# Moving squares, low halves and scalings from GpSimd to ScalarE and VectorE, and splitting a bias as a 128x32 tile

## The chip, the cores and the metric

The program runs on all 8 cores of one Trainium2 chip at once, each core with its own share of the work and without exchange between the cores. A core has TensorE (PE: matrix products and transposes), VectorE (DVE), ScalarE (ACT), GpSimd (POOL), SyncE (SP, which issues most transfers) and sixteen DMA engines. The metric is the device time of the slowest core in microseconds. The kernel before takes 560.38 us in the median of 3 runs (559.14 to 579.6).

## The reference

One step of a decoder with two layers in float32: a Mamba-2 mixer and an MLP, then a gating mixer and an MLP, each with a norm ahead of it and its result added to x. There is a prompt of 512 positions and a group of 8 samples. Cut to what the change touches:

```python
def mamba2_mixer(h, ..., norm_g, w_out):
    ...
    y = y.reshape(b, l, D_INNER) * jax.nn.silu(z)
    yg = y.astype(jnp.float32).reshape(b, l, SSD_GROUPS, D_INNER // SSD_GROUPS)
    yg = yg * lax.rsqrt(jnp.mean(yg * yg, axis=-1, keepdims=True) + RMS_EPS)
    y = (yg.reshape(b, l, D_INNER) * norm_g).astype(h.dtype)
    return y @ w_out, new_conv, new_ssm

def chunk_mlp_mixer(h, chunk_len, pos, w_in, b_in, v_g, w_s, b_s, w_out):
    gz = jax.nn.gelu(h @ w_in + b_in, approximate=False)
    u = gz[..., :CM_WIDTH]
    v = rmsnorm(gz[..., CM_WIDTH:], v_g)
    mask = np.tril(np.ones((chunk_len, chunk_len), dtype=bool))
    w = jnp.where(mask, w_s[:, pos][:, :, pos], 0)
    vc = v.reshape(b, n, chunk_len, CM_GROUPS, CM_GROUP_DIM)
    s = jnp.einsum('gts,bnsgd->bntgd', w, vc) + b_s[:, pos].T[:, :, None]
    out = u * s.reshape(b, l, CM_WIDTH).astype(u.dtype)
    return out @ w_out, v

def squared_relu_mlp(h, w_up, w_down):
    a = jax.nn.relu(h @ w_up)
    return (a * a) @ w_down
```

## The kernel before

**Blocks.** All large weights come in 120 blocks of 1 MB (128 partitions x 2048 numbers), numbered in the order of their use: 0 to 23 the input projection of the first mixer (8 groups of heads, three blocks each), 24 to 31 its output projection (`B_OUT` = 24), 32 to 63 the first MLP (`B_MLP0` = 32), 64 to 87 the gating mixer (`B_CM` = 64), 88 to 119 the second MLP (`B_MLP1` = 88). A float32 product is made of pieces: a block is split into a high half (a rounded copy) and a low half (block minus high half), the left operand likewise, and TensorE adds three products, high by high, high by low and low by high (L563). In this text "low 32" is the low half of block 32.

**One block's way.** SyncE fetches it (L433) into one of eleven places. ScalarE's `prepare` makes the high half with a Copy (L953). VectorE's `prepare` makes the low half with a subtraction (L1213), or GpSimd does, in `make_low` (L444), for the blocks in `POOL_LOWS`: 26, 28, 30, 32, 33, 56, 60, 65 and 89. TensorE uses the halves (L563). Split halves have three places, later four, and ScalarE waits before it writes into one until TensorE has used the block that was there.

**Places of raw blocks.** Seven places form a ring. Four more (`EXTRA`) lie in memory that the first mixer gives back: the eighth holds block 31, the others 32 then 41, 37 then 46, and 38 then 47. SyncE issues a transfer when both halves of the block that was in its place are made; for 37 and 38 it waits instead for the last group's gate (L1371, `yz_done` at 8). SyncE works through the blocks in order, so one that waits holds back all behind it.

**Order on the engines.** There is no scheduler: each engine runs its instructions in the order in which the code writes them, and waits on semaphores. `prepare(n)` makes all halves up to block n that this engine has not made yet, so its calls say where in an engine's order a block's work stands. On VectorE, around the end of the first mixer, stand the inputs of the last group's scan (L1308 and below; L1321 is one small product of it), `gate_y` (L1365, L1371: the gate times y), `norm_y` (L1375, L1379: the root's inverse and two scalings), `y_low` (L1384), `states` (L1349, L1355: the state handed out) and, in `add_products`, the sum x + product (L1452), from which the next norm starts.

**GpSimd's part.** In the first mixer it prepares masks and moves states (L447 to L501). Then it sends out `conv_rows` (L503), makes lows 26, 28, 30, 32 and 33, sends the last state (L510) and goes on to the MLP: the 16 squares of the two MLPs (`squares`, L460), one for each chunk of 512 hidden columns, behind ScalarE's Relu (L1139) and ahead of TensorE's transposes (L835), of which ScalarE copies the high half (L1117). Between them it clears and fetches the bias rows (L513, L516), fetches the mixing matrices and v's gain (L530, L531) and makes lows 56 and 60. In the gating mixer it makes low 65, multiplies the mixing matrices by the mask (L535) and scales v by its gain (L543) and by its norm (L548); in front of the second MLP it makes low 89.

**The bias.** The gating mixer adds `b_in` (two halves of 2048) with a small matrix product in `bias_columns`. Its right operand has three rows on partitions 0, 32 and 64: the high part, the low part and the high part again. Each row comes from HBM as it is (L516), ScalarE rounds 65 partitions of it (L1131) and VectorE subtracts on one partition (L1483), 2048 numbers long, for each half.

Of the kernel before, what the change touches and what calls it, by code (L numbers as in the profile page):

```python
# [120 lines left out]

def program(nc):
# [25 lines left out]
    with ctx:  # L148
# [292 lines left out]
        def _(pool):  # L441
# [69 lines left out]
            def bias_rows(i):  # L511

                nc.gpsimd.memset(b_rows[i], 0.0).then_inc(b_cleared, 1)  # L513
                pool.wait_ge(b_cleared, i + 1)
                for row in B_ROWS:
                    pool.dma_start(b_rows[i][row:row + 1, :], b_cm_in[1 - i:2 - i, :]).then_inc(b_landed[i], 16)  # L516

            squares(0, 0, 0, 2)

            pool.wait_ge(ylo_done, GROUPS)  # L520
            pool.wait_ge(st_stored[0], 16 * GROUPS // 2)
            pool.wait_ge(st_stored[1], 16 * GROUPS // 2)
            bias_rows(0)
            squares(0, 0, 2, 4)
# [9 lines left out]
            pool.wait_ge(wmix_landed, 16)  # L534
            nc.gpsimd.tensor_tensor(wmix[:, :, :], wmix[:, :, :], mask[:, :].unsqueeze(1).broadcast_to([P, GROUPS, P]), ALU.mult)\  # L535
              .then_inc(wmix_done, 1)

            pool.wait_ge(vg_landed, 16)
            for i in range(4):

                pool.wait_ge(vss_done, i + 1)
                part = gv[:, 0, i * 512:(i + 1) * 512]
                nc.gpsimd.tensor_tensor(part, part, vg[:, 0, i * 512:(i + 1) * 512], ALU.mult).then_inc(v_gained, 1)  # L543
            pool.wait_ge(vr_done, 1)
            pool.wait_ge(v_gained, 4)
            for i in range(4):
                part = gv[:, 0, i * 512:(i + 1) * 512]
                nc.gpsimd.tensor_scalar(part, part, rstd[:, 12:13], None, ALU.mult).then_inc(v_done, 1)  # L548
# [390 lines left out]
        def _(act_e):  # L939
# [180 lines left out]
            def mlp(base, n, j0):  # L1120
                prepare(base + 1)
                norm(n, base + 2)
                for c in range(FC):
# [525 lines left out]
```

## Time and profile before

| what | us |
|---|---|
| median of 3 runs (559.14 to 579.6) | 560.38 |
| the profiled execution, device time | 561.25 |
| its span on the slowest core (core 5) | 559.5 |
| spans of the eight cores | 553.3 to 559.5 |
| PE busy in the span | 523.0 (93%) |
| PEld, TensorE's weight loads | 434.2 (78%) |
| DVE busy | 461.4 (82%) |
| ACT busy | 391.1 (70%) |
| POOL busy | 152.3 (27%) |

The profile shows one execution on its slowest core. All times are counted from the start of the span. A group's busy time is the sum of its instructions; "idle" or "waits" is the time in which an engine stood still ahead of an instruction, with the instruction that released it. The granted clock is the share of TensorE's full clock that it got. A share of busy time over the whole span mixes stages with different limits, so stretches of the span are told apart below. The device time is 1.75 us above the span, which is what lies around it.

### The profile page before, as it was taken

The page shows a single profiled execution, that of the slowest core. Times are in us where ns is not written, and L with a number is a line of the kernel's source. Part 1 is how long each engine was busy: PE and PEld are TensorE (multiplying, and loading weights), DVE is VectorE, ACT ScalarE, POOL GpSimd, SP SyncE. Part 2 cuts the span into 40 slices and gives each one's busy share as a digit, 9 for nine tenths or more (in the row PEclk, how much of TensorE's full clock was granted, in tenths as well). Part 3 has the DMA queues.
Part 4 walks back from the last instruction along what each step waited for, and adds up shares of the span by engine and source line. Part 5 has one row for each costly group of instructions (what it writes and reads, how often), then busy time and mean ns, then how long its engine had stood idle before and what let it go on. Part 6 is the DMA issues. An engine that isn't in the chain of part 4 may idle for free.

```text
span 559.5 us, 7222 instructions; the slowest of 8 cores (553.3 to 559.5 us)
## 1 busy us (share of the span) xinstructions
PE 523.0 (93%) x2700; PEld 434.2 (78%) x2700; DVE 461.4 (82%) x544; ACT 391.1 (70%) x438; POOL 152.3 (27%) x95
## 2 busy tenths in 40 slices
PE   3999999999999999988699999889999999999895
PEld 3789788989888888876478887677778877878774
DVE  2767899888888889888789988988779869988764
ACT  5765666767575848495488788648997788776672
POOL 1211010202020202057726335533393033012220
PEclk9999999999999999999899999989999999999999
DMA  8995252626162626298879999999999999999941
GB/s 211 350 342 209 75 188 77 195 73 211 56 233 59 218 70 204 78 306 289 279 247 290 336 319 318 339 340 307 302 327 331 338 334 318 331 337 339 337 171 39
DMA packets 21523, 135.98 MB, mean 243 GB/s; under 512 B 3024, under 2 KB 3792, under 8 KB 6128
## 3 DMA queue, kind: packets, MB, share of 16 engines
q1 hardware_dynamic: 19440, 129.00, 70.2%
q0 software_dynamic: 2048, 6.51, 3.5%
q8 instruction: 22, 0.36, 0.3%
q14 instruction: 13, 0.11, 0.1%
HBM read 132.72 MB, written 2.79 MB: 242 GB/s over the span
## 4 chain that ended last, share of the span: by engine, by line
PE 51%; issue 20%; DVE 10%; ACT 10%; POOL 8%; DMA 1%; SPq 0%; ACTq 0%; POOLq 0%; DVEq 0%
PE ps L563 38%; POOL arena L460 4%; ACT w_hi L953 4%; DVE w_lo L1213 4%; POOL arena L548 2%; PE ps L697 2%; PE ps L660 2%; DMA arena<-x_in 1%; ACT h L953 1%; PE ps L688 1%; DVE arena L1379 1%; DVE h L1213 1%; PE ps L716 1%; DVE arena L1349 1%; PE ps L719 1%
## 5 line engine op out<-in xcount | busy, mean ns | idle before, releaser
L1213 DVE TENSOR_TENSOR w_lo<-w_raw,w_hi 128x2048 fp32r<-128x2048 f32 (+1 forms) x83 | 197.5, 2386 | 31.8 <-ACT w_hi L953 31.1
L563 PE MATMUL ps<-w_hi,h 128*128 128x512 f32 (+1 forms) x656 | 198.1, 376 | 9.3 <-DVE h L1470 8.8
L953 ACT ACTIVATE w_hi<-w_raw 128x2048 fp32r<-128x2048 f32 (+1 forms) x91 | 172.5, 1903 | 23.6 <-DMA w_raw<-w_blocks 15.2
L563 PEld LDWEIGHTS ps<-w_hi,h 128*128 128x128 f32 x656 | 120.2, 189 | 35.4 <-DVE h L1470 12.6
L563 PE MATMUL ps<-w_lo,h 128*128 128x512 f32 (+1 forms) x328 | 121.7, 371 | 0.0
L563 PE MATMUL ps<-h,w_hi 128*128 128x512 f32 x368 | 115.5, 395 | 0.0
L563 PEld LDWEIGHTS ps<-h,w_hi 128*128 128x128 f32 x368 | 68.1, 188 | 13.4
L563 PE MATMUL ps<-h,w_lo 128*128 128x512 f32 x184 | 71.7, 390 | 0.0
L563 PEld LDWEIGHTS ps<-w_lo,h 128*128 128x128 f32 x328 | 62.1, 189 | 9.9
L460 POOL TENSOR_TENSOR arena<-arena 128x512 f32<-128x512 f32 x16 | 38.5, 2404 | 108.9 <-ACT arena L1139 108.9
L563 PE MATMUL ps<-h 128*128 128x512 f32 x264 | 66.6, 399 | 0.5 <-DVE h L1213 0.5
L1213 DVE TENSOR_TENSOR h<-w_raw,h 128x2048 fp32r<-128x2048 f32 x22 | 54.5, 2479 | 10.3 <-ACT h L953 10.1
L444 POOL TENSOR_TENSOR w_lo<-w_raw,w_hi 128x2048 fp32r<-128x2048 f32 x8 | 43.0, 5380 | 50.6 <-ACT w_hi L953 50.6
L563 PEld LDWEIGHTS ps<-h 128*128 128x128 f32 x264 | 48.2, 188 | 10.6 <-DVE h L1213 1.0
L1293 DVE SCALAR_TENSOR_TENSOR arena<-ps,feat_sb,arena 128x511 f32<-128x511 f32 (+2 forms) x72 | 53.6, 745 | 1.7
L953 ACT ACTIVATE h<-w_raw 128x2048 fp32r<-128x2048 f32 x22 | 42.1, 1913 | 4.1 <-DMA w_raw<-w_blocks 2.8
L563 PEld LDWEIGHTS ps<-h,w_lo 128*128 128x128 f32 x184 | 34.5, 188 | 7.4
L494 POOL DMA_DIRECT2D arena<-hstate x8 | 4.6, 578 | 125.5 <-DVE arena L1349 125.5
L1012 ACT ACTIVATE arena<-ps,feat_sb 128x512 f32<-128x512 f32 x24 | 18.7, 778 | 24.2 <-PE ps L563 19.7
L1117 ACT ACTIVATE h<-ps 128x512 fp32r<-128x512 f32 x20 | 11.9, 598 | 22.2 <-PE ps L835 22.1
L450 POOL TENSOR_TENSOR yT_hi<-mask_sb,arena 128x512 fp32r<-128x512 f32 x8 | 9.3, 1156 | 65.7 <-PE ps L689 48.8
L1074 ACT ACTIVATE arena<-ps 128x256 f32<-128x256 f32 x8 | 3.1, 385 | 26.8 <-PE ps L563 26.8
(210 smaller groups left out, 711.1 us busy)
## 6 DMA issues: line engine op xcount, KB each, us to landing
w_raw<-w_blocks SPq DMA_DIRECT2D x112, 1024.0 KB, 11.1
arena<-w_blocks SPq DMA_DIRECT2D x7, 1024.0 KB, 5.6
arena<-hstate POOLq DMA_DIRECT2D x8, 256.0 KB, 3.1
st_out<-arena POOLq DMA_DIRECT2D x8, 256.0 KB, 3.0
arena<-x_in SPq DMA_DIRECT2D x3, 512.0 KB, 6.1
w_raw<-w_blocks SPq DMA_DIRECT2D x2, 512.0 KB, 11.7
arena<-vg POOLq DMA_DIRECT2D x1, 1024.0 KB, 14.6
x<-x_in SPq DMA_DIRECT2D x1, 512.0 KB, 8.9
```

Of the source, the lines that this page charges most:

```text
L444: nc.gpsimd.tensor_tensor(low(b), raw(b), high(b).bitcast(F32), ALU.subtract).then_inc(pool_lo_done, 1)
L450: nc.gpsimd.tensor_tensor(a_masked[i], mask[:, :].unsqueeze(1).broadcast_to([P, HPG, CH]), a_parts[:, i, HPG * g:HPG * g + HPG].unsqueeze( ...
L460: nc.gpsimd.tensor_tensor(a_tokm[:, (j0 + c) % 2, :], a_relu[:, c % 2, :], a_relu[:, c % 2, :], ALU.mult)\
L548: nc.gpsimd.tensor_scalar(part, part, rstd[:, 12:13], None, ALU.mult).then_inc(v_done, 1)
L563: mm = pe.matmul(out, left[a], right[b], start=first and n == 0, stop=last and n == 2)
L660: pe.matmul(ps[:, bank, 0:2 * (TS - t0)].rearrange("p (a t) -> p a t", a=2), w[0][:, k, P:2 * P], h[:, :, k, t0:TS], start=k == 0, stop=False)
L697: pe.matmul(ps[:, B_BTR, GD:2 * GD], b_tok[:, c, :], xdt[:, c, :], start=c == 0, stop=c == NC - 2)
L953: nc.scalar.activation(high(b)[:, cols], raw(b)[:, cols], ACT.Copy).then_inc(hi_done, 1)
L1012: nc.scalar.activation(act_tile(g, i), src, ACT.Identity, bias=feat[:, c0 + 4:c0 + 5], scale=feat[:, c0 + 3:c0 + 4]).then_inc(tap0_done, 1)
L1117: nc.scalar.activation(aT(h_hi, j), ps[:, TR + j % 2, :].rearrange("p (k t) -> p k t", t=CH), ACT.Copy)\
L1213: nc.vector.tensor_tensor(low(b)[:, cols], raw(b)[:, cols], high(b)[:, cols].bitcast(F32), ALU.subtract).then_inc(lo_done, 1)
L1293: nc.vector.scalar_tensor_tensor(out=dst, in0=src, scalar=feat[:, c0 + tap:c0 + tap + 1], in1=dst, op0=ALU.mult, op1=ALU.add).then_inc(tap ...
```

## The change

- `POOL_LOWS` shrinks to blocks 33, 65 and 89. Lows 26, 28, 30, 32, 56 and 60 are made by VectorE's `prepare`.
- In VectorE's order `prepare(B_OUT + 5)` between the last group's gate and its norm becomes `prepare(B_OUT + 6)`.
- The 16 squares become a Square of ScalarE right behind each Relu. GpSimd's `squares` goes.
- The bias comes as one 128x32 tile, both halves one under the other, into the memory of `conv_rows`. ScalarE rounds it and VectorE subtracts, 128x32 each. GpSimd clears the operand's partitions, and six transfers of 64 pieces of 128 bytes place the parts in their rows. `bias_columns` waits for these transfers.
- The mask product of the mixing matrices and the scaling of v go to VectorE, where gain and norm are one instruction for each 512 columns.
- On GpSimd the last state's transfer and the bias transfer stand ahead of low 33.

```diff
-POOL_DOWNS = (5, 6)
-POOL_LOWS = (B_OUT + 2, B_OUT + 4, B_OUT + 6, B_MLP0, B_MLP0 + 1,
-             *(place(MLP_ORDER, B_MLP0, "down", c, 0) for c in POOL_DOWNS), B_CM + 1, B_MLP1 + 1)
+POOL_LOWS = (B_MLP0 + 1, B_CM + 1, B_MLP1 + 1)
...
-            def squares(done, j0, c0, c1):
-
-                for c in range(c0, c1):
-                    pool.wait_ge(relu_done, done + c + 1)
-                    if j0 + c >= 2:
-                        pool.wait_ge(a_tr, j0 + c - 1)
-                    nc.gpsimd.tensor_tensor(a_tokm[:, (j0 + c) % 2, :], a_relu[:, c % 2, :], a_relu[:, c % 2, :], ALU.mult)\
-                      .then_inc(a_ready, 1)
-                    if j0 == 0 and c in POOL_DOWNS:
-                        make_low(place(MLP_ORDER, B_MLP0, "down", c, 0))
...
-            make_low(B_OUT + 2)
-            make_low(B_OUT + 4)
-            make_low(B_OUT + 6)
-            make_low(B_MLP0)
-            make_low(B_MLP0 + 1)
             pool.wait_ge(st_add, GROUPS)
             pool.dma_start(st_out[GROUPS - 1], stage[:, (GROUPS - 1) % 2]).then_inc(st_stored[(GROUPS - 1) % 2], 16)
...
+            pool.wait_ge(conv_stored, 16)
+            pool.dma_start(b_cols, b_cm_in.rearrange("i (p j) -> (i p) j", j=32)).then_inc(b_landed, 16)
+
+            def bias_rows():
+
+                pool.wait_ge(w_used, W_OUT)
+                for i in range(2):
+                    nc.gpsimd.memset(b_parts[i].bitcast(F32), 0.0).then_inc(b_cleared, 1)
+                pool.wait_ge(b_cleared, 2)
+                pool.wait_ge(b_hi_done, 1)
+                pool.wait_ge(b_lo_done, 1)
+                for i in range(2):
+                    parts = slice(P // 2 * (1 - i), P // 2 * (2 - i))
+                    for row, src in zip(B_ROWS, (b_hi, b_lo, b_hi)):
+                        pool.dma_start(b_parts[i].bitcast(F32)[row:row + 1, :], src[parts, :]).then_inc(b_placed, 16)
+
+            make_low(B_MLP0 + 1)
             for turns in EXTRA:
                 pool.wait_ge(hi_done, turns[-1] + 1)
                 low_made(pool, turns[-1])
-            bias_rows(1)
-            squares(0, 0, 4, 5)
+            bias_rows()
             pool.dma_start(wmix[:, :, :], wmix_in).then_inc(wmix_landed, 16)
             pool.dma_start(vg[:, 0, :], vg_in[0].partition_broadcast(P)).then_inc(vg_landed, 16)
-            squares(0, 0, 5, FC)
             make_low(B_CM + 1)
...
-                    if n == 0 and c in (4, 5):
-
-                        act_e.wait_ge(b_landed[c - 4], 16 * len(B_ROWS))
-                        act_e.wait_ge(w_used, W_OUT)
-                        nc.scalar.activation(b_parts[c - 4], b_rows[c - 4], ACT.Copy).then_inc(b_hi_done, 1)
+                    if n == 0 and c == 1:
+
+                        act_e.wait_ge(b_landed, 16)
+                        nc.scalar.activation(b_hi.bitcast(F32R), b_cols, ACT.Copy).then_inc(b_hi_done, 1)
...
-                    if j0 + c >= 2:
-                        act_e.wait_ge(a_ready, j0 + c - 1)
                     nc.scalar.activation(a_relu[:, c % 2, :], ps[:, UP + c % 2, :], ACT.Relu, scale=rstd[:, 4 + n:5 + n])\
                       .then_inc(relu_done, 1)
+                    act_e.wait_ge(relu_done, (c if n == 0 else FC + c) + 1)
+                    if j0 + c >= 2:
+                        act_e.wait_ge(a_tr, j0 + c - 1)
+                    nc.scalar.activation(a_tokm[:, (j0 + c) % 2, :], a_relu[:, c % 2, :], ACT.Square).then_inc(a_ready, 1)
...
-            prepare(B_OUT + 5)
+            prepare(B_OUT + 6)
...
+            dve.wait_ge(wmix_landed, 16)
+            nc.vector.tensor_tensor(wmix[:, :, :], wmix[:, :, :], mask[:, :].unsqueeze(1).broadcast_to([P, GROUPS, P]), ALU.mult)\
+              .then_inc(wmix_done, 1)
...
+            def gain_v(i):
+                dve.wait_ge(vr_done, 1)
+                dve.wait_ge(vg_landed, 16)
+                part = gv[:, 0, i * 512:(i + 1) * 512]
+                nc.vector.scalar_tensor_tensor(out=part, in0=part, scalar=rstd[:, 12:13], in1=vg[:, 0, i * 512:(i + 1) * 512],
+                                               op0=ALU.mult, op1=ALU.mult).then_inc(v_done, 1)
```

VectorE's order at the end of the first mixer, before, from the last group's gate to the sum x + product (the `L1213` rows are lows 29 and 31, lows 28, 30 and 32 being GpSimd's):

```order
L1365 SCALAR_TENSOR_TENSOR arena<-arena,feat_sb,ps 128x128 x2
L1371 TENSOR_TENSOR arena<-arena,ps 128x256
L1213 TENSOR_TENSOR w_lo<-w_raw,w_hi 128x2048
L1375 RECIPROCAL arena<-arena 128x128
L1379 SCALAR_TENSOR_TENSOR arena<-arena,feat_sb 128x128 x2
L1384 TENSOR_TENSOR yT_lo<-arena,yT_hi 128x256
L1213 TENSOR_TENSOR h<-arena,h 128x2048
L1349 TENSOR_TENSOR arena<-arena 128x512
L1355 TENSOR_TENSOR arena<-arena,ps 128x512
L1452 TENSOR_TENSOR x<-x,ps 128x512
```

The same place now, on VectorE, where the line numbers are 31 smaller (`L1182` is the low half, `L1421` the sum):

```order
L1334 SCALAR_TENSOR_TENSOR arena<-arena,feat_sb,ps 128x128 x2
L1340 TENSOR_TENSOR arena<-arena,ps 128x256
L1182 TENSOR_TENSOR w_lo<-w_raw,w_hi 128x2048 x3
L1344 RECIPROCAL arena<-arena 128x128
L1348 SCALAR_TENSOR_TENSOR arena<-arena,feat_sb 128x128 x2
L1353 TENSOR_TENSOR yT_lo<-arena,yT_hi 128x256
L1182 TENSOR_TENSOR h<-arena,h 128x2048
L1318 TENSOR_TENSOR arena<-arena 128x512
L1324 TENSOR_TENSOR arena<-arena,ps 128x512
L1182 TENSOR_TENSOR w_lo<-arena,w_hi 128x2048
L1421 TENSOR_TENSOR x<-x,ps 128x512
```

Three lows (28, 29, 30) now stand between gate and norm where one stood, and low 32 stands ahead of the sum. Low 26 stands further ahead, in front of the last group's scan.

ScalarE's order in one chunk of the second MLP, before (`L953` is a block's high half, `L1139` the Relu, `L1117` the high half of the transposed squares):

```order
L953 ACTIVATE w_hi<-w_raw 128x2048
L1139 ACTIVATE arena<-ps,rstd 128x512
L953 ACTIVATE h<-w_raw 128x2048
L953 ACTIVATE w_hi<-w_raw 128x2048 x2
L1117 ACTIVATE h<-ps 128x512
```

The same chunk of ScalarE now (`L921`, `L1104` and `L1085` are these three):

```order
L921 ACTIVATE w_hi<-w_raw 128x2048
L1104 ACTIVATE arena<-ps,rstd 128x512
L1109 ACTIVATE arena<-arena 128x512
L921 ACTIVATE h<-w_raw 128x2048
L921 ACTIVATE w_hi<-w_raw 128x2048 x2
L1085 ACTIVATE h<-ps 128x512
```

The square (`L1109`) stands between the Relu and the next block's copy; nothing else of the chunk has moved.

## Rows read from the trace of the kernel before

**Rows 1.** Stretches: us, busy by engine (count), granted clock, DMA share, GB/s.

```profile
235.00:296.00 61.00, 51.77 (x260) 41.69 (x260) 51.10 (x50) 41.85 (x47) 33.67 (x11) 0.97 0.80 264
296.00:480.00 184.00, 177.26 (x798) 143.50 (x797) 158.42 (x104) 145.79 (x130) 74.48 (x35) 0.99 0.99 324
480.00:537.00 57.00, 54.19 (x242) 43.39 (x242) 46.53 (x24) 39.43 (x28) 11.13 (x5) 1.00 1.00 337
275.00:280.00 5.00, 5.00 (x22) 4.17 (x21) 1.91 (x5) 3.16 (x6) 3.19 (x2) 0.74 1.01 385
```

**Rows 2.** ScalarE's waits, 296 to 480 us: total us, times, longest.

```profile
ACT h L1117 <- PE ps L835: 18.7, 13, 5.1
```

**Rows 3.** ScalarE's waits, 480 to 545 us.

```profile
ACT w_hi L953 <- DMA w_raw<-w_blocks: 14.5, 14, 2.0
ACT h L953 <- DMA w_raw<-w_blocks: 2.8, 3, 1.3
```

**Rows 4.** SyncE's weight transfers (L433), 293 to 543 us.

```profile
L433 SPq DMA_DIRECT2D arena<-w_blocks x2: 328/328/328, 293.3 to 295.5; - x2
...
DMA to landing us min/median/max: 4.8/12.0/18.9
```

**Rows 5.** SyncE's timeline: start, us, engine, line, operation, count.

```profile
258.17 0.80 SPq L433 DMA_DIRECT2D arena<-w_blocks  x2
...
272.81 0.33 SPq L433 DMA_DIRECT2D arena<-w_blocks  x1
```

**Rows 6.** GpSimd's timeline: its five lows, 26, 28, 30, 32, 33.

```profile
242.57 4.58 POOL L444 TENSOR_TENSOR w_lo<-w_raw,w_hi 128x2048 fp32r<-128x2048 f32 x1 [2.16 <-ACT w_hi L953]
250.43 4.87 POOL L444 TENSOR_TENSOR w_lo<-w_raw,w_hi 128x2048 fp32r<-128x2048 f32 x1 [3.27 <-ACT w_hi L953]
258.05 6.72 POOL L444 TENSOR_TENSOR w_lo<-w_raw,w_hi 128x2048 fp32r<-128x2048 f32 x1 [2.75 <-ACT w_hi L953]
267.51 5.22 POOL L444 TENSOR_TENSOR w_lo<-arena,w_hi 128x2048 fp32r<-128x2048 f32 x1 [2.75 <-ACT w_hi L953]
272.69 5.00 POOL L444 TENSOR_TENSOR w_lo<-w_raw,w_hi 128x2048 fp32r<-128x2048 f32 x1
```

**Rows 7.** VectorE's timeline, 224 to 275 us.

```profile
224.67 0.61 DVE L1379 SCALAR_TENSOR_TENSOR arena<-arena,feat_sb 128x128 f32<-128x128 f32 x2
...
237.63 0.68 DVE L1349 TENSOR_TENSOR arena<-arena 128x512 f32<-128x512 f32 x1
...
244.90 2.54 DVE L1321 TENSOR_TENSOR arena<-arena 128x256 f32<-128x256 f32 x1
...
253.05 2.66 DVE L1379 SCALAR_TENSOR_TENSOR arena<-arena,feat_sb 128x128 f32<-128x128 f32 x2
...
257.72 0.42 DVE L1371 TENSOR_TENSOR arena<-arena,ps 128x256 f32<-128x256 f32 x1
258.06 2.28 DVE L1213 TENSOR_TENSOR w_lo<-w_raw,w_hi 128x2048 fp32r<-128x2048 f32 x1
260.69 0.95 DVE L1375 RECIPROCAL arena<-arena 128x128 f32<-128x128 f32 x1 [0.34 <-ACT arena L1048]
261.67 3.51 DVE L1379 SCALAR_TENSOR_TENSOR arena<-arena,feat_sb 128x128 f32<-128x128 f32 x2
...
268.21 5.07 DVE L1349 TENSOR_TENSOR arena<-arena 128x512 f32<-128x512 f32 x1
...
273.92 0.68 DVE L1452 TENSOR_TENSOR x<-x,ps 128x512 f32<-128x512 f32 x1
```

**Rows 8.** TensorE's timeline at the end of the last MLP.

```profile
544.66 0.66 PE L835 MATMUL ps<-ident,arena 128*128 128x128 f32 x4 [0.21 <-POOL arena L460]
```

**Rows 9.** Lines by form: line, count, busy us, mean ns, idle before.

```profile
L1131 ACT ACTIVATE yT_lo<-arena 65x2048 fp32r<-65x2048 f32 x1 | 1.9, 1912 | 0.0
...
L1165 ACT ACTIVATE arena<-arena 128x512 f32<-128x512 f32 x4 | 2.5, 635 | 0.1
...
L1213 DVE TENSOR_TENSOR w_lo<-w_raw,w_hi 128x2048 fp32r<-128x2048 f32 x82 | 196.3, 2400 | 31.7 <-ACT w_hi L953 31.1
```

More of the change, by code:

```diff
@@ L268, in program @@
         gated = a_tokm
-        b_rows = [part[0:B_ROWS[2] + 1, :] for part in (arena[:, u_at:u_at + CMW], gv[:, 0, :])]
+        b_cols, b_hi, b_lo = (conv_rows.rearrange("p a b -> p (a b)")[:, 32 * i:32 * i + 32] for i in range(3))
         b_parts = [part.rearrange("p k t -> p (k t)")[0:B_ROWS[2] + 1, :] for part in (yT_hi, yT_lo)]
@@ L327, in program @@
             sem("relu_done"), sem("a_ready"), sem("a_tr"), sem("a_hi_done"), sem("a_lo_done"))
-        vg_landed, gfin_landed, wmix_landed, b_landed = sem("vg_landed"), sem("gfin_landed"), sem("wmix_landed"), [sem("b_landed0"), sem("b_landed1")]
-        b_cleared, b_hi_done, b_lo_done = sem("b_cleared"), sem("b_hi_done"), sem("b_lo_done")
+        vg_landed, gfin_landed, wmix_landed, b_landed = sem("vg_landed"), sem("gfin_landed"), sem("wmix_landed"), sem("b_landed")
+        b_cleared, b_hi_done, b_lo_done, b_placed = sem("b_cleared"), sem("b_hi_done"), sem("b_lo_done"), sem("b_placed")
         wmix_done, gelu_done, vss_done, vsum_done, vroot_done, vr_done, v_done = (
@@ L336, in program @@
             sem("mix_mm"), sem("v_stored"), [sem("y_done0"), sem("y_done1")], sem("y_stored"))
-        gained, v_gained = sem("gained"), sem("v_gained")
+        gained = sem("gained")
         block = ctx.enter_context(nc.Block())
@@ L503, in _ @@
             pool.dma_start(conv_out, conv_rows[:, :, :]).then_inc(conv_stored, 16)
-            make_low(B_OUT + 2)
-            make_low(B_OUT + 4)
-            make_low(B_OUT + 6)
-            make_low(B_MLP0)
-            make_low(B_MLP0 + 1)
             pool.wait_ge(st_add, GROUPS)
             pool.dma_start(st_out[GROUPS - 1], stage[:, (GROUPS - 1) % 2]).then_inc(st_stored[(GROUPS - 1) % 2], 16)
[L511 to L524, printed above, removed]
+            pool.wait_ge(conv_stored, 16)
[12 more added lines that the diff above has]
+            make_low(B_MLP0 + 1)
             for turns in EXTRA:
@@ L527, in _ @@
                 low_made(pool, turns[-1])
-            bias_rows(1)
-            squares(0, 0, 4, 5)
+            bias_rows()
             pool.dma_start(wmix[:, :, :], wmix_in).then_inc(wmix_landed, 16)
             pool.dma_start(vg[:, 0, :], vg_in[0].partition_broadcast(P)).then_inc(vg_landed, 16)
-            squares(0, 0, 5, FC)
             make_low(B_CM + 1)
[L534 to L548, printed above, removed]
             pool.wait_ge(v_done, 4)
@@ L553, in _ @@
             pool.dma_start(gfin[:, 0, :], gfin_in[0].partition_broadcast(P)).then_inc(gfin_landed, 16)
-            squares(FC, FC + W_CM, 0, FC)
             pool.wait_ge(v_stored, 32)
-            pool.wait_ge(conv_stored, 16)
+            for parity in range(2):
+                pool.wait_ge(st_stored[parity], 16 * GROUPS // 2)
         @block.tensor
@@ L873, in bias_columns @@
                 half = 0 if kind == "v" else 1
-                pe.wait_ge(b_lo_done, 2)
+                pe.wait_ge(b_placed, 16 * 2 * len(B_ROWS))
                 pe.wait_ge(rows_done, 2)
@@ L1478, in mlp @@
                         a_low(j0 + c - 1)
-                    if n == 0 and c in (6, 7):
-                        half, row = c - 6, slice(B_ROWS[1], B_ROWS[1] + 1)
-                        dve.wait_ge(b_hi_done, half + 1)
-                        nc.vector.tensor_tensor(b_parts[half][row, :], b_rows[half][row, :], b_parts[half][row, :].bitcast(F32),
-                                                ALU.subtract).then_inc(b_lo_done, 1)
+                    if n == 0 and c == 1:
+                        dve.wait_ge(b_hi_done, 1)
+                        nc.vector.tensor_tensor(b_lo.bitcast(F32R), b_cols, b_hi, ALU.subtract).then_inc(b_lo_done, 1)
                     prepare(place(MLP_ORDER, base, "up", c, 1) + (AHEAD if c else 2))
@@ L1503, in _ @@
             nc.vector.reciprocal(rstd[:, 12:13], root[:, 12:13]).then_inc(vr_done, 1)
+            def gain_v(i):
[4 more added lines that the diff above has]
+                                               op0=ALU.mult, op1=ALU.mult).then_inc(v_done, 1)
+            for i in range(4):
+                gain_v(i)
             def gate(i, after):
```

## Prediction, made before the changed kernel had run

> **What bounds the kernel now.** A weight block (1 MB) is fetched by SyncE, copied by ScalarE into its high half, reduced by VectorE or GpSimd to its low half ("low n" for block n), and used by TensorE. I read the stretches of the span first [rows 1]. From 296 to 480 us the sixteen DMA engines are busy 0.99 of the time, from 480 to 537 all of it; from 235 to 296 only 0.80. TensorE is busy too (177.26 of 184, 54.19 of 57), so its busy time alone doesn't say who leads. The waits of ScalarE do, since it takes each block as it lands: from 296 to 480 its largest sum of waits, 18.7 us, is for TensorE's transposes [rows 2]; from 480 on it waits almost only for transfers, 14.5 and 2.8 us in 17 waits [rows 3]. The blocks thus land ahead of their use at first, and that lead is spent at 480. A block takes 12.0 us in the median from issue to landing, where 4.8 us is the least [rows 4]: several are always under way. So from 296 to 537 the weight stream runs without a gap, and three things alone can move the end: what is unused before 296 (20% of 61, 12.2 us), the 1% of 184 (1.8 us), and the tail behind the last landings.
>
> What holds the stream back before 296 is in SyncE's issues [rows 5]. Blocks 37 and 38 go out at 258.17, behind the gate of the last group (L1371, which ends at 258.14 [rows 7]). Block 41 goes out at 272.81, right after GpSimd has made low 32 (267.51 + 5.22 = 272.73 [rows 6]). Block 46, the first of the two issues that begin at 293.3 [rows 4], waits for low 37 on VectorE, at the end of a chain that runs through the addition to x (L1452) at 273.92. VectorE is late there because of GpSimd. L1349 takes 0.68 us at 237.63, but 5.07 us at 268.21: it starts while GpSimd makes low 32 and ends 0.55 us after that low does [rows 6, 7]. L1321 takes 2.54 us beside low 26; the two L1379 take 2.66 us beside low 28 and 3.51 us beside low 30. L1452, with one input in PSUM, takes its 0.68 us in the middle of low 33. A GpSimd low holds up any VectorE instruction with both inputs in SBUF until it is done.
>
> **The change part by part.** *Lows 26, 28, 30 and 32 go to VectorE.* There each costs 2.28 us (L1213 [rows 7]): 4 x 2.28 = 9.1 us more in its queue. GpSimd then makes none until low 33, and the stretched instructions shrink back. L1349 gives 5.07 - 0.68 = 4.4. The pair of L1379 took 0.61 us at 224.67 [rows 7], so 2.05 + 2.90 = 4.95 here; L1321, of L1371's size (0.42 [rows 7]), gives at most 2.1. That is 11.5 us back against 9.1, some 2.4 us in favour.
>
> The path gives the same. Low 26 comes ahead of L1321, the work around the two changes by +2.3 and -2.1, and the pair at 253.05 waits for a root from ScalarE as before; it ends 2.05 us earlier, of which I keep 1.9, as a copy of ScalarE may stand ahead of the root. The gate ends at 256.2 instead of 258.14. Then VectorE makes lows 28, 29 and 30 (three times 2.28) until 263.0; reciprocal and pair, 0.95 + 0.6, end at 264.6 instead of 265.18; y's parts and low 31 take 3.0 as now (265.18 to 268.21), L1349 and the sum behind it 0.7 each: 269.2 instead of 274.0. Low 32 now stands ahead of the addition, until 271.5. The addition thus starts at 271.5 instead of 273.92: 2.4 us earlier. TensorE waits longer for low 28 (258.5; GpSimd had it at 250.43 + 4.87 = 255.3 [rows 6]), but its 12 matmuls at 0.224 us (54.19 over 242 [rows 1]) and the sums behind them end near 261.8, before VectorE wants the root at 263.0. Low 33 stays on GpSimd and starts behind low 32, from 271.5 to about 276: nothing in VectorE's queue up to there has both inputs in SBUF.
>
> So the issues move: blocks 37 and 38 by -1.9, 41 by -1.3, 46 by -2.4 us. The stream behind them moves by 2.4, and by a little more where a square no longer stretches a low: 2.6. The upper end is 4: TensorE's clock stands at 0.74 from 275 to 280 after TensorE has waited [rows 1], between its two levels (2.4 and 1.2 GHz), and if it stays up there TensorE gets through the same work in 5 x 0.74 = 3.7 us, a further 1.3. The lower end is 1.3, block 41's.
>
> The Trainium skill ("Perfetto Trace Analysis", Optimizing Scalar/DVE Operations) says that GpSimd and VectorE share a read port, so that moving work between the two might not help. By that rule this part would be worth 0; the rows say 2.4, since a low holds the port for 4.6 to 6.7 us on GpSimd and 2.28 us on VectorE.
>
> *Sixteen squares go to ScalarE.* One costs 0.635 us there (L1165 [rows 9]), about 0.7 with its wait for the Relu, 16 x 0.7 = 11 us, against which two copies of bias rows go (L1131, 1.91 each [rows 9]). ScalarE's idle time hides it: 184 - 145.79 = 38 us and 57 - 39.43 = 17.6 us [rows 1]. Behind the Relu stands a block's copy, which from 480 on waits for its landing in any case. If the cover is gone it costs up to 11 - 3.8 = 7 us. The order of ScalarE has no table load at the squares. At the end of the last MLP TensorE waited 0.21 us for a square [rows 8]: that goes, 0.2.
>
> *Bias.* Two VectorE instructions on one partition of 2048 elements, each as long as a low, become one of 128x32, and the rows are placed by six transfers of 128-byte pieces. GpSimd issues them behind low 47, in the middle of the first MLP; their first reader, the bias product of the gating mixer, comes when that MLP and the next norm are done. No row shows such a transfer. Six issues of 0.33 to 0.80 us [rows 5] are 2 to 5 us of a queue that has nothing urgent behind it, and six times 8 KB are a twentieth of a block, which takes 1024 KB / 337 GB/s = 3.1 us [rows 1]: bounds 0 and +0.2, and I take 0. The transfers of the mixing weights and of v's gain move up behind it: the same bytes in the same stream, 0.
>
> *The rest on VectorE, beyond 296:* lows 56 and 60, the mask product (128x1024, half of 2.28) and the scaling of v (four of 128x512, 0.7 each): 4.6 + 1.2 + 2.8 = 8.6 us more, against the bias and the lows that GpSimd stretched. The stream hides it, as blocks are under way all the time. Bounds: -1.8 us, if all that is unused there goes, and +1.2, if the mask product delays an issue where few are under way. I take -0.3.
>
> Sum: -2.6 - 0.3 - 0.2 = -3.1 us. The profiled execution took 561.25 us (span 559.5), 0.87 above the median 560.38; the same sum on the median gives 557.3.
>
> **Rivals.** *Even exchange:* what the port gives back, the moved lows take, because VectorE's queue and not the port is what is full in 240 to 274. For it: 11.5 against 9.1 is a small difference of large terms, and low 28 comes 3 us later to TensorE. Against it: the path above goes through waits that shrink. Then only the 0.2 us of the tail is left: 560.2. The rule of the Trainium skill named above would make this of the change.
>
> *VectorE, not the stream, leads throughout:* then all that GpSimd stole counts. L1213 has a mean of 2.40 us over 82 lows [rows 9], where 2.28 is the least: 9.8 us, with the 11.5 above 21.3; added are 4 + 2 lows and 4 us of v and mask, less 4.6 for the bias, 13. Net -8, and GpSimd's own scaling of v no longer stands before the mixing products, by estimate 2 more: -10, which the unused 12.2 us would have to yield: 550. Against it stand the 0.99 and 1.00 of rows 1.
>
> *Slower: ScalarE becomes late.* The square stands between the Relu and the next block's copy. Place: each of the 16 chunks of the MLPs. Price: 0.7 us a chunk, 11 - 3.8 = 7 us, 567. It decides from the point where ScalarE idles less than 0.7 us per chunk ahead of a copy; now it has 17.3 us in 17 waits from 480 to 545 [rows 3], about 1.0 each, and four copies to a chunk. In the first MLP its idle time is spent on TensorE's transposes, which is less safe.
>
> **How the numbers follow.** Forecast 0.62, even exchange 0.16, VectorE leading 0.10, ScalarE late 0.12. The predicted time is the forecast's, 557.3, with a range of its own from 554.4 to 560.1 (stream -4 or -1.3 with the middle at -1.8 or +1.2, each end with the tail's 0.2). The prices of VectorE leading and ScalarE late, 550 and 567, are their far ends; a range from 550.0 to 564.0 holds the forecast, the even exchange and about half of these two, and leaves out some 2 in 10 with what I have not thought of. A change of 2% (11.2 us) is about what a measurement of this kernel tells from none. Faster by more needs the far end of the second rival, 0.05; slower by more needs the price of the third and something beside it, 0.05; within 2%, 0.90.
>
> **What would show it.** Right: L1349 and both L1379 back near 0.7 and 0.6 us; the gate's end near 256.2, the addition near 271.5, block 46 issued near 290.9; DMA share still 0.99 behind it and the last issue some 2.6 us earlier; ScalarE still waiting for landings from 480 on. Wrong: two-input instructions of VectorE still stretched with GpSimd idle; ScalarE no longer waiting for landings at the end, or the DMA share falling below 0.97 from 296 on; block 46 earlier and the last block's issue not.

## The result and the profile after

| | before | changed |
|---|---|---|
| median, us (5 runs each) | 560.38 | 553.53 |
| ratio, 95% interval | | 0.9878 [0.9851, 0.9904] |
| profiled execution, us | 561.25 | 553.53 |
| span of its slowest core, us | 559.5 (core 5) | 551.8 (core 3) |

The change makes the kernel 6.8 us (1.2%) faster: the interval is clear of 1, and the change is less than 2%. The forecast was 3.1 us. Three of the ten runs (579.6 us before, 584.05 and 605.86 after) were in a slower state of the chip, and the ratio leaves them out. Lines of the changed kernel are smaller by about 31: L1182 is VectorE's low half, L921 ScalarE's copy, L442 GpSimd's low, L1318 the first product of the states, L1348 the pair of scalings, L1340 the gate, L1421 the addition.

The stretches of the span, which answer to [rows 1]: DMA share 0.87 before 296 us instead of 0.80, and from 296 to 480 1.00 instead of 0.99.

```profile
235.00:296.00 61.00, 55.80 (x280) 44.83 (x279) 51.47 (x56) 45.79 (x52) 8.01 (x6) 0.97 0.87 281
296.00:480.00 184.00, 181.80 (x826) 147.59 (x824) 153.67 (x110) 151.22 (x137) 18.55 (x15) 1.00 1.00 334
480.00:530.00 50.00, 45.46 (x199) 36.48 (x198) 39.08 (x20) 36.82 (x29) 0.00 (x0) 0.97 0.99 334
260.00:265.00 5.00, 5.00 (x20) 4.06 (x20) 3.76 (x5) 0.37 (x1) 0.00 (x0) 0.75 1.02 346
275.00:280.00 5.00, 5.00 (x26) 3.97 (x24) 3.61 (x6) 4.75 (x9) 1.15 (x1) 1.00 0.98 282
```

The share moved by one hundredth from 296 to 480, but the last column went from 324 to 334 GB/s. The last two rows show TensorE's granted clock. It fell to 0.74 at 275 to 280 before; now it stays up there, and falls to 0.75 at 260 to 265, after a wait for low 28 (below).

VectorE's timeline, answering to [rows 7]:

```profile
246.02 0.41 DVE L1290 TENSOR_TENSOR arena<-arena 128x256 f32<-128x256 f32 x1
...
252.94 0.61 DVE L1348 SCALAR_TENSOR_TENSOR arena<-arena,feat_sb 128x128 f32<-128x128 f32 x2
...
255.22 0.42 DVE L1340 TENSOR_TENSOR arena<-arena,ps 128x256 f32<-128x256 f32 x1
255.56 6.69 DVE L1182 TENSOR_TENSOR w_lo<-w_raw,w_hi 128x2048 fp32r<-128x2048 f32 x3
263.45 0.95 DVE L1344 RECIPROCAL arena<-arena 128x128 f32<-128x128 f32 x1 [1.20 <-ACT arena L1016]
264.44 0.61 DVE L1348 SCALAR_TENSOR_TENSOR arena<-arena,feat_sb 128x128 f32<-128x128 f32 x2
...
268.08 0.69 DVE L1318 TENSOR_TENSOR arena<-arena 128x512 f32<-128x512 f32 x1
...
269.41 2.29 DVE L1182 TENSOR_TENSOR w_lo<-arena,w_hi 128x2048 fp32r<-128x2048 f32 x1
271.61 0.68 DVE L1421 TENSOR_TENSOR x<-x,ps 128x512 f32<-128x512 f32 x1
```

What GpSimd had stretched has shrunk: L1290 (L1321 before) from 2.54 to 0.41 us, the pairs from 2.66 and 3.51 to 0.61, L1318 from 5.07 to 0.69. The gate ends at 255.64 (forecast 256.2), the addition starts at 271.61 (forecast 271.5). The row at 263.45 has a wait of 1.20 us for the root that the forecast did not have.

GpSimd's timeline, answering to [rows 6], where one low is left of five:

```profile
269.79 0.54 POOL L492 DMA_DIRECT2D st_out<-arena  x1 [29.48 <-DVE arena L1324]
270.32 0.54 POOL L494 DMA_DIRECT2D conv_rows<-b_cm  x1
270.87 5.28 POOL L442 TENSOR_TENSOR w_lo<-w_raw,w_hi 128x2048 fp32r<-128x2048 f32 x1
```

Low 33 starts at 270.87, behind two transfer issues, of which the first waits for the states. At that time low 32 has been running on VectorE since 269.41.

TensorE's timeline around its waits, the last row answering to [rows 8], where the 0.21 us are gone:

```profile
257.99 0.47 PE L531 MATMUL ps<-w_hi,yT_hi 128*128 128x512 f32 x1 [2.07 <-DVE w_lo L1182]
...
272.35 0.66 PE L741 MATMUL ps<-ident,x 128*128 128x128 f32 x4 [1.11 <-DVE x L1421]
...
536.70 0.60 PE L803 MATMUL ps<-ident,arena 128*128 128x128 f32 x4
```

SyncE's timeline, answering to [rows 5], and its weight transfers (L431), answering to [rows 4]:

```profile
255.67 0.80 SPq L431 DMA_DIRECT2D arena<-w_blocks  x2
...
271.77 0.33 SPq L431 DMA_DIRECT2D arena<-w_blocks  x1
```

```profile
L431 SPq DMA_DIRECT2D arena<-w_blocks x2: 327/328/328, 289.2 to 291.4; - x2
...
DMA to landing us min/median/max: 7.2/16.5/19.5
```

Block 41 goes out at 271.77 (272.81 before) and block 46 at 289.2 (293.3 before; forecast 290.9). A block is under way for 16.5 us in the median instead of 12.0; at no lower a rate, this means more of them at once.

ScalarE's waits from 296 to 480 us, answering to [rows 2]:

```profile
ACT w_hi L921 <- DMA w_raw<-w_blocks: 12.9, 14, 1.5
ACT h L1085 <- PE ps L803: 8.1, 9, 1.2
```

It waits for landings in this stretch already, where before its largest waits were all for TensorE, and for TensorE's transposes it waits 8.1 us instead of 18.7. From 480 on, answering to [rows 3]:

```profile
ACT w_hi L921 <- DMA w_raw<-w_blocks: 13.4, 12, 1.5
```

The lines by form that answer to [rows 9]; a square takes 0.634 us on ScalarE, and the low halves have come down from 2400 to 2288 ns:

```profile
L1109 ACT ACTIVATE arena<-arena 128x512 f32<-128x512 f32 x16 | 10.1, 634 | 0.5
...
L1182 DVE TENSOR_TENSOR w_lo<-w_raw,w_hi 128x2048 fp32r<-128x2048 f32 x87 | 198.3, 2288 | 31.4 <-ACT w_hi L921 31.1
```

### The profile page after: what moved, and what is told of

Read it like the earlier page. It is cut to its first block, busy times and chain, and to the rows that moved or that the text cites. A ratio compares the mean times of both kernels' runs of the same rounds, so it can differ in the third digit from the quotient of the medians.

```text
span 551.8 us, 7204 instructions; the slowest of 8 cores (546.3 to 551.8 us)
## 1 busy us (share of the span) xinstructions
PE 522.3 (95%) x2700; PEld 434.1 (79%) x2700; DVE 449.3 (81%) x554; ACT 397.6 (72%) x453; POOL 57.1 (10%) x65
## 4 chain that ended last, share of the span: by engine, by line
PE 50%; DMA 18%; ACT 10%; DVE 9%; issue 9%; SPq 2%; POOL 1%; ACTq 0%; DVEq 0%; POOLq 0%
PE ps L531 40%; DMA w_raw<-w_blocks 18%; ACT w_hi L921 4%; DVE w_lo L1182 4%; PE ps L665 2%; PE ps L628 1%; PE ps L656 1%; DVE arena L1262 1%; ACT h L921 1%; DVE h L1182 1%; SPq L417 1%; PE ps L684 1%; PE ps L687 1%; POOL w_lo L442 1%; PE ps L803 1%
## 5 line engine op out<-in xcount | busy, mean ns | idle before, releaser
L1182 DVE TENSOR_TENSOR w_lo<-w_raw,w_hi 128x2048 fp32r<-128x2048 f32 (+1 forms) x88 | 199.8, 2280 | 31.6 <-ACT w_hi L921 31.1
L921 ACT ACTIVATE w_hi<-w_raw 128x2048 fp32r<-128x2048 f32 (+1 forms) x91 | 172.9, 1902 | 31.5 <-DMA w_raw<-w_blocks 28.9
L1182 DVE TENSOR_TENSOR h<-w_raw,h 128x2048 fp32r<-128x2048 f32 x22 | 50.4, 2290 | 14.3 <-ACT h L921 14.3
L921 ACT ACTIVATE h<-w_raw 128x2048 fp32r<-128x2048 f32 x22 | 41.9, 1906 | 3.5 <-DMA w_raw<-w_blocks 3.5
L442 POOL TENSOR_TENSOR w_lo<-w_raw,w_hi 128x2048 fp32r<-128x2048 f32 x3 | 14.5, 4836 | 80.8 <-ACT w_hi L921 80.8
L1085 ACT ACTIVATE h<-ps 128x512 fp32r<-128x512 f32 x20 | 11.9, 594 | 9.8 <-PE ps L803 9.8
L1439 DVE TENSOR_TENSOR h<-ps,h 128x512 fp32r<-128x512 f32 x20 | 13.7, 685 | 5.7 <-ACT h L1085 5.7
L993 ACT ACTIVATE arena<-arena 128x512 f32<-128x512 f32 (+1 forms) x32 | 16.6, 542 | 0.3 <-DVE arena L1268 0.2
```

The lines of the kernel that those rows point to most:

```text
L442: nc.gpsimd.tensor_tensor(low(b), raw(b), high(b).bitcast(F32), ALU.subtract).then_inc(pool_lo_done, 1)
L921: nc.scalar.activation(high(b)[:, cols], raw(b)[:, cols], ACT.Copy).then_inc(hi_done, 1)
L993: nc.scalar.activation(act_tile(g, i), act_tile(g, i), ACT.Silu).then_inc(silu_done, 1)
L1085: nc.scalar.activation(aT(h_hi, j), ps[:, TR + j % 2, :].rearrange("p (k t) -> p k t", t=CH), ACT.Copy)\
L1182: nc.vector.tensor_tensor(low(b)[:, cols], raw(b)[:, cols], high(b)[:, cols].bitcast(F32), ALU.subtract).then_inc(lo_done, 1)
L1439: nc.vector.tensor_tensor(aT(h_lo, j), ps[:, TR + j % 2, :].rearrange("p (k t) -> p k t", t=CH), aT(h_hi, j).bitcast(F32), ALU.subtract).t ...
```

## The experiments

Each set ran on one chip, the sets on several. Ratios are to the kernel before on the same chip, with their 95% interval. After the first trace I held two theories. LOWS: GpSimd's lows hold VectorE, 26 to 32 ahead of block 46, 56 and 60 late in the first MLP. SQUARES: the sixteen squares do it.

**First set: one part of the change alone on the kernel before.**

```diff
a_only
-POOL_LOWS = (B_OUT + 2, B_OUT + 4, B_OUT + 6, B_MLP0, B_MLP0 + 1, ...
+POOL_LOWS = (B_MLP0 + 1, ...
-            prepare(B_OUT + 5)
+            prepare(B_OUT + 6)
-            make_low(B_OUT + 2)
-            make_low(B_OUT + 4)
-            make_low(B_OUT + 6)
-            make_low(B_MLP0)
             make_low(B_MLP0 + 1)
             pool.wait_ge(st_add, GROUPS)
             pool.dma_start(st_out[GROUPS - 1], ...
l_only
-             *(place(MLP_ORDER, B_MLP0, "down", c, 0) for c in POOL_DOWNS), B_CM + 1, B_MLP1 + 1)
+             B_CM + 1, B_MLP1 + 1)
s_only: the ScalarE part of the change's diff, squares() gone
v_only: the last two pieces of the change's diff
```

> The kernel before with lows 26, 28, 30 and 32 on VectorE and nothing else of the change. Theory LOWS (a low on GpSimd holds VectorE; of the 6.8 us gained, lows 26 to 32 give some 3 to 4 at the issue of block 46, and lows 56 and 60 the rest): 557.0 us, 2.5 to 4 below the kernel before, block 46 issued 4 us earlier. Theory SQUARES (the sixteen squares of GpSimd, 38.5 us of a held port, give most of the 6.8): 559.5, within 1.5 of before, since the lead won before 296 us is lost again by TensorE's waits in the first MLP.

> The kernel before with lows 56 and 60 on VectorE and nothing else. Theory LOWS: in the trace of before VectorE's low halves at 345.17 and 358.80 take 5.17 and 5.75 us beside these two, the low half of the squares (L1470) stands behind them, and TensorE waits 1.93 and 2.52 us; without them both waits go and the kernel takes 557.0, 2.5 to 4 below before. Theory SQUARES: the waits stay near 1.5 us each since the squares still come late, 559.5, within 1.5 of before.

> The kernel before with the sixteen squares on ScalarE and nothing else. Theory LOWS: lows 56 and 60 still stretch VectorE's to over 5 us and TensorE still waits 1.5 to 2.5 us twice; 559.5, within 1.5 of before. Theory SQUARES: TensorE's waits for L1470 fall below 0.5 us and the kernel takes 557, 2.5 to 4 below before. My predicted rival that ScalarE becomes late: 562 or more.

> The kernel before with the mask product and the scaling of v on VectorE and nothing else. Both theories: no change, 560.4 within 1.0, since TensorE waited 0.2 us for the scaling of v. A third theory, that GpSimd's 13.3 us of scaling and its four products hold VectorE from 395 to 423 us and so the issues of the weights: 2 us or more below before, and the 300 GB/s at 390 to 410 us rises to 335.

| kernel | ratio | interval |
|---|---|---|
| a_only | 1.0034 | [1.0017, 1.0051] |
| l_only | 0.9993 | [0.9976, 1.0010] |
| s_only | 0.9957 | [0.9939, 0.9975] |
| v_only | 0.9996 | [0.9981, 1.0012] |

Neither theory holds. s_only, where GpSimd still makes lows 56 and 60 but no longer behind squares, comes near SQUARES' time (2.4 us, interval 1.4 to 3.4, against 2.5 to 4), but not by its path: from 235 to 480 us TensorE waits 5.4 us for the low half of the squares, as before (5.0). And a_only, the part that I had put first, makes the kernel slower. GpSimd's and VectorE's timelines of a_only show why:

```profile
268.78 4.54 POOL L444 TENSOR_TENSOR w_lo<-w_raw,w_hi 128x2048 fp32r<-128x2048 f32 x1 [27.60 <-ACT w_hi L949]
```

```profile
269.00 6.47 DVE L1209 TENSOR_TENSOR w_lo<-arena,w_hi 128x2048 fp32r<-128x2048 f32 x1
275.39 0.67 DVE L1448 TENSOR_TENSOR x<-x,ps 128x512 f32<-128x512 f32 x1
```

Low 33 starts 0.22 us ahead of VectorE's low 32, which then takes 6.47 us, and the addition behind it starts at 275.39. In the changed kernel the same two meet the other way round: low 32 takes 2.29, and low 33 5.28 instead of 4.54. Whichever of these two starts first keeps the other out until it ends. The Trainium skill says this of a VectorE instruction with two inputs in SBUF and a GpSimd instruction that reads SBUF ("SBUF — State Buffer", SBUF: two separate sides: the shared pair is an exclusive lock, which the first to start has for its whole instruction); the two pairs of rows agree with it.

In l_only TensorE's waits late in the first MLP shrink as expected. First the kernel before, then l_only, TensorE's waits from 345 to 372 us:

```profile
PE ps L563 <- DVE h L1470: 4.5, 2, 2.5
```

```profile
PE ps L561 <- DVE h L1468: 0.8, 1, 0.8
```

The time stays the same: taken alone, those 4.5 us did not set the end of this kernel. The squares on ScalarE cost nothing that shows; the rival "ScalarE late" falls.

**Second set: the order of low 33.** a_order is a_only with three lines changed places; the next two add a part each; low33_first undoes the order in the changed kernel.

```diff
a_order
-            make_low(B_MLP0 + 1)
             pool.wait_ge(st_add, GROUPS)
             pool.dma_start(st_out[GROUPS - 1], ...
+            make_low(B_MLP0 + 1)
low33_first, on the changed kernel
             pool.dma_start(conv_out, ...
+            make_low(B_MLP0 + 1)
             pool.wait_ge(st_add, GROUPS)
...
-            make_low(B_MLP0 + 1)
             for turns in EXTRA:
```

> As a_only, and on GpSimd the last state's transfer stands ahead of low 33, as in the change. Theory ORDER (in a_only low 33 began at 268.78 and held VectorE's low 32 from 269.00 to 275.39; in the changed kernel it begins at 270.87, when low 32 already runs): low 32 takes 2.3 us again, block 46 is issued 3 to 5 us earlier than in the kernel before, and the kernel is 2.5 to 4.5 us faster than it. Theory LEAD LOST (the lead at block 46 is there, but TensorE's waits for L1470 behind lows 56 and 60 eat it): block 46 3 to 5 us earlier and the time within 1.5 us of before. If low 32 still takes over 5 us, ORDER falls.

> As a_order, with the squares on ScalarE. Theory ORDER with squares as a smaller second term (s_only alone gave 2.4 us): 5 to 6.5 us faster than before, block 46 4 to 5 us earlier. Theory LEAD LOST: 2 to 3 us faster than before, as lows 56 and 60 still hold VectorE and TensorE still waits some 4.5 us for L1470.

> As a_order, with lows 56 and 60 on VectorE. Theory ORDER: as a_order within 1 us, since l_only took TensorE's waits away and moved no landing. Theory LEAD LOST: 5 to 6.8 us faster than before, all of the gain, since what l_only could not show alone (there the stream had no lead to lose) shows here.

> The changed kernel with low 33 put back ahead of the last state's transfer and the bias transfer on GpSimd, nothing else. Theory ORDER: low 32 is held to over 5 us, block 46 is issued 4 to 6 us later than in the changed kernel, and the time is 3 to 5 us above it, 2 to 4 below before. Rival (the order is worth nothing, squares and lows do it): within 1 us of the changed kernel, 6 to 7 below before.

| kernel | ratio | interval |
|---|---|---|
| a_order | 0.9925 | [0.9899, 0.9950] |
| a_order_squares | 0.9907 | [0.9880, 0.9935] |
| a_order_lows | 0.9920 | [0.9895, 0.9946] |
| low33_first | 1.0007 | [0.9988, 1.0026] |

The theory ORDER holds. In a_order low 32 takes 2.28 us again, on VectorE:

```profile
271.19 2.28 DVE L1209 TENSOR_TENSOR w_lo<-arena,w_hi 128x2048 fp32r<-128x2048 f32 x1
```

Its price is larger than I had written: low33_first loses the whole gain and not half of it. GpSimd's and VectorE's timelines of low33_first:

```profile
270.28 4.54 POOL L442 TENSOR_TENSOR w_lo<-w_raw,w_hi 128x2048 fp32r<-128x2048 f32 x1 [28.87 <-ACT w_hi L921]
```

```profile
270.50 6.47 DVE L1182 TENSOR_TENSOR w_lo<-arena,w_hi 128x2048 fp32r<-128x2048 f32 x1
276.89 0.67 DVE L1421 TENSOR_TENSOR x<-x,ps 128x512 f32<-128x512 f32 x1
```

The same 6.47 us again, and the addition at 276.89 instead of 271.61. With low 33 ahead of the last state's transfer, the rest of the change as a whole gains nothing; in a_order that one transfer ahead of it is enough, without the bias.

**Third set: the change without one part.**

> Lows 26 to 32 on VectorE with low 33 behind the last state's transfer, squares on ScalarE, lows 56 and 60 on VectorE: the change without the bias and without the mask product and v. Theory ORDER AND SUM (each of these edits is worth a little and they add: 4.2 us by a_order, some 1 by the squares): 5 to 5.5 us below before, and the 1.5 us to the changed kernel are the bias. Theory TOGETHER (squares and lows 56 and 60 hold VectorE in the same place, so one alone leaves the other's hold and only both give it back): 6 to 7 us below before.

> The changed kernel with the mask product and the scaling of v back on GpSimd. As v_only was worth nothing: within 1 us of the changed kernel, 6 to 7.5 below before. If the bias is the remaining term, this is 1 to 2 us faster than a_order_squares_lows, from which it differs by the bias alone. Rival (GpSimd's 13 us of scaling hold the stream once the rest is faster): 2 us or more above the changed kernel.

> The changed kernel with lows 56 and 60 back on GpSimd. Theory ORDER AND SUM: within 1 us of the changed kernel, 6 to 7 below before, although VectorE's low halves beside them take 4 to 6 us again. Theory TOGETHER: 1.5 to 2.5 us above the changed kernel.

> The changed kernel with the sixteen squares back on GpSimd, behind low 33 and among its other work as before. Theory ORDER AND SUM: some 1 us above the changed kernel, 5 to 6.5 below before. Theory TOGETHER: 1.5 to 2.5 above it, 4.3 to 5 below before.

| kernel | ratio | interval |
|---|---|---|
| a_order_squares_lows | 0.9883 | [0.9865, 0.9900] |
| no_v | 0.9893 | [0.9876, 0.9911] |
| no_l | 0.9887 | [0.9869, 0.9904] |
| no_s | 0.9878 | [0.9861, 0.9895] |

None of them lies apart from the changed kernel. The first has neither bias nor v, so the gain is there without these two. TOGETHER falls as well as SUM, since squares or lows 56 and 60 can be put back singly without a loss that shows. The second set does not fit this well: a_order_lows and a_order_squares differ from no_s and no_l by bias and v alone, and take 0.9920 and 0.9907. They ran on another chip, and their intervals touch or overlap those of no_s and no_l, so the two sets don't settle it.

**Fourth set: on one chip.** Between a_order and the changed kernel some 2 us remained, measured on different chips. The last kernel here is new: it makes low 28 earlier.

```diff
low28_early, on the changed kernel
             add_earlier(GROUPS - 1)
+            prepare(B_OUT + 4)
             norm_y(GROUPS - 2)
```

> The kernel before itself, for its trace on the chip of the next three. Both theories: ratio 1.000. From landing of block 46 to landing of block 119, mean of the eight cores: 240.5 us in the first trace, 236 to 242 here, depending on the chip.

> The changed kernel itself on the same chip. Ratio 0.988 to 0.990. Theory TWO TERMS (4 us up to block 46's issue and 2 to 3 behind it): block 46 lands 3.5 to 4.5 us earlier than in before_again, and 46 to 119 takes 2 to 3 us less. Theory ONE TERM (all of it is there at block 46, and the 4.4 us less behind it were another chip): block 46 lands 5 us or more earlier and 46 to 119 takes the same within 1.

> Lows 26 to 32 on VectorE with low 33 behind the last state's transfer, alone, on the same chip. Theory TWO TERMS: 4 us below before (0.9925 again), 2 to 3 above changed_again, of which 46 to 119 shows 1.5 or more. Theory ONE TERM: within 1.2 us of changed_again, 0.988 to 0.990.

> The changed kernel with low 28 made ahead of the norm of group 6, where VectorE waits 1.45 us for a root, instead of behind the last gate. In the changed kernel TensorE waited 2.07 us for low 28, its clock fell to 0.75 at 260 to 265, and VectorE then waited 1.20 for the last root. If this chain leads up to block 46: TensorE's wait goes, the addition comes 2 to 2.8 us earlier, block 46 too, and the time is 1.5 to 2.8 us below changed_again. Rival (the stream between 296 and 530 is all that counts now): block 46 2 us earlier and the time within 0.8.

The landings are means over the eight cores of the profiled execution, worked out from the records of SyncE's transfers.

| kernel | ratio, interval | median | block 46 lands | from there to block 119 |
|---|---|---|---|---|
| before_again | 1.0000 [0.9984, 1.0017] | 559.30 | 298.7 | 238.8 |
| changed_again | 0.9893 [0.9871, 0.9914] | 552.78 | 295.4 | 235.5 |
| a_order_again | 0.9927 [0.9912, 0.9941] | 554.89 | 295.3 | 237.9 |
| low28_early | 0.9846 [0.9826, 0.9867] | 550.09 | 293.7 | 234.9 |

TWO TERMS holds in kind: the changed kernel is 3.3 us earlier at block 46 (3.5 to 4.5 expected) and 3.3 faster behind it (2 to 3 expected). The lows with the order of low 33 give all that there is at block 46 (3.4 us); behind it the full change gains 2.4 us more than they do alone, as the medians do (2.1). The two ratios' intervals just touch.

low28_early gains what was expected: 2.7 us below the changed kernel, the best version of the study. Its VectorE and TensorE timelines, the latter with its one wait between 250 and 284 us, and one of its stretches:

```profile
251.01 2.28 DVE L1182 TENSOR_TENSOR w_lo<-w_raw,w_hi 128x2048 fp32r<-128x2048 f32 x1
...
256.79 4.49 DVE L1182 TENSOR_TENSOR w_lo<-w_raw,w_hi 128x2048 fp32r<-128x2048 f32 x2
261.20 0.94 DVE L1344 RECIPROCAL arena<-arena 128x128 f32<-128x128 f32 x1
...
269.35 0.68 DVE L1422 TENSOR_TENSOR x<-x,ps 128x512 f32<-128x512 f32 x1
```

```profile
265.96 0.89 PE L531 MATMUL ps<-h,yT_hi 128*128 128x512 f32 x2 [2.17 <-DVE h L1182]
```

```profile
265.00:270.00 5.00, 4.04 (x11) 3.21 (x12) 4.97 (x5) 1.84 (x2) 2.46 (x3) 0.66 0.99 298
```

VectorE makes low 28 in the gap ahead of the norm, the row at 261.20 has no wait for a root any more (263.45 with 1.20 above), and the addition is at 269.35. The wait for low 28 is gone, but TensorE now waits 2.17 us for low 31 (1.11 in the changed kernel), and its clock falls to 0.66 behind that instead. Block 46 lands 1.7 us earlier than in the changed kernel, where 2 to 2.8 was expected.

**Fifth set.**

```diff
low28_low32_early, on low28_early
             y_low(GROUPS - 1)
-            prepare(B_OUT + 7)
+            prepare(B_MLP0)
             states(GROUPS - 1)
no_s_no_l: no_s with lows 56 and 60 in squares() as before
```

> The changed kernel with the squares and lows 56 and 60 back on GpSimd: what is left of the second term by the bias and the work on v. Theory EITHER (squares or lows 56 and 60 on their own engine are enough to keep the stream fed, and the bias isn't): 0.992 to 0.993 of before, as a_order, and at 385 to 400 us some 325 GB/s instead of 340. Theory BIAS (the two bias copies on ScalarE and the two one-partition subtractions on VectorE were the second term): 0.988 to 0.990, as the changed kernel.

> As low28_early, with low 32 ahead of the last states on VectorE, so that block 41 is issued 1.4 us earlier, while the addition stays and low 33, which GpSimd starts behind the states, comes 2 us later and with it block 43. Theory CHAIN (the addition, and behind it TensorE, set block 46): within 0.8 us of low28_early, 0.984 to 0.986 of before. Rival (the first blocked issue, block 41's, sets the stream): 1 to 1.5 us below low28_early, 0.982 to 0.983.

no_s_no_l takes 0.9918 [0.9890, 0.9947]: near a_order, as EITHER has it, but the interval takes in BIAS's 0.990. EITHER's other sign missed: at 385 to 400 us it moves 336 GB/s (mean of the eight cores), not 325; low28_low32_early, with squares and lows moved, moves 338 on the same chip and is only 1.3 us faster from block 46's landing to block 119's (238.5 against 239.8). So EITHER is not shown. low28_low32_early takes 0.9869 [0.9839, 0.9899]: an earlier block 41 (issued at 268.2 in the mean, against 268.9, half of what was expected) gains nothing that shows, and the rival's 0.982 to 0.983 lies outside. It isn't apart from low28_early nor from the changed kernel.

## Why the forecast had the first mechanism and missed the size

- **First term, the four lows: forecast 2.6, measured 4.1** (a_order_again, 0.9927, interval 3.3 to 4.9 us of 559.5; 3.4 of it at block 46's landing). The held instructions shrank as written, gate and addition came within 0.6 us of the forecast. The mis-sized step is the choice of 2.6 where the upper end was 4: TensorE's clock does stay up at 275 to 280, 1.00 instead of 0.74 [rows 1], which I had priced at 1.3 us and left out. The eight cores bear this out. In before_again block 46 is issued 18.05 us behind the start of the addition on the three cores whose clock fell ahead of the addition and was back, and 19.3 to 20.8 on the five where it fell behind it; in a_order_again 18.05 on all eight. In the mean that is 1.1 us, and the addition itself comes 3.1 us earlier, where 2.4 was forecast. (The forecast's own sum for the addition, 264.6 + 3.0 + 2 x 0.7 + 2.28, gives 271.3 and not 271.5.)
- **Low 28.** "Before VectorE wants the root" missed. TensorE waited 2.07 us for low 28, its clock fell to 0.75 at 260 to 265, so the 12 matmuls took 4.4 us instead of 2.7, and VectorE waited 1.20 for the root. That the addition came near 271.5 all the same is luck: the gate, 0.6 us earlier than forecast, hid a part of the miss. low28_early shows what it cost, 2.7 us.
- **The condition that I did not see.** "Low 33 starts behind low 32" came true, but I took it as given, without a reason, so that it held is luck. It rests on the transfer of the last state standing ahead of low 33 on GpSimd; without that, a_only shows +0.3% and low33_first nothing (1.0007).
- **Second term, behind block 46: forecast 0.3, measured about 2** (0.9893 against 0.9927 on one chip). The step that failed is "three things alone can move the end", with 1.8 us for 296 to 480: I took the bound from the DMA share, 0.99. The same rows have 324 GB/s where the next stretch has 337, and by these the bound is 184 x 13 / 337 = 7.1 us. Which edits yield it is shown only in part. With the squares and lows 56 and 60 both off GpSimd it is there without bias and v (a_order_squares_lows, 0.9883), and with either back in the changed kernel it still is (no_s, no_l). But either added to a_order brought nothing clear of noise (0.9907 and 0.9920 against 0.9925 on one chip), and no chip has all of these. The chip may count: on those of the first, second and fifth sets no kernel took less than 238.5 us from block 46's landing to block 119's, on that of the third all four took 236.2 to 237.2. Through which waits the stream gains stays open.
- **Bias, v, tail.** Nothing speaks against the forecast: v_only takes 0.9996; no_v, which differs from a_order_squares_lows by the bias alone, is not apart from it; the 0.21 us at the last squares are gone.
- **Rivals.** Even exchange fell (0.9927 for the lows alone), but only with low 33 out of the way: without that the rule of the Trainium skill that the prediction names ("Perfetto Trace Analysis", Optimizing Scalar/DVE Operations: moving work between GpSimd and VectorE might not help) describes a_only, 1.0034. VectorE leading may have a part in the second term, at a fifth of its price; this is not shown. ScalarE late fell: s_only 0.9957.
- **What a measurement tells.** The forecast took 2% for about the least that shows here. The intervals are 0.15 to 0.3% to either side, so a change of half a per cent shows.

## What to carry to other kernels

When work is moved off an engine that keeps another out, as GpSimd's lows did here, look at the instruction that stays: which of the two starts first at their next meeting decides, and here one transfer issue ahead of it was worth as much as all that was moved. Bound a stream by its GB/s in a stretch beside the best stretch, not by the busy share of its engines. A wait that an experiment removes without moving the end (l_only) did not set the end of that kernel, however large it stands in the table.

## What was not expected of the hardware

- A start 0.22 us earlier on GpSimd (268.78 against 269.00) cost VectorE 4.2 us; 1.46 us later (270.87 against 269.41) it cost VectorE nothing and GpSimd 0.74.
- DMA engines at a busy share of 0.99 moved 324 GB/s (296 to 480 us before) and 334 (480 to 530 after), at 1.00 334 (296 to 480 after) and 337 (480 to 537 before): the share hid 3 to 4% of throughput. Blocks were under way for 12.0 us in the median before and 16.5 after.
